# Gate products of one trunk layer as seven half-size block products in place of eight, with weight sums on VectorE

**Profiler page.** One profiled execution on the slowest core, in us unless ns is written; L12 is line 12 of the kernel. 1 busy time (PEld: TensorE's weight loads), 2 busy tenths in 40 slices (PEclk: granted clock), 3 DMA queues, 4 the chain that ended last, 5 costly groups with the idle time before them and its releaser, 6 DMA issues.

```text
span 2253.8 us, 18543 instructions
## 1 busy us (share of the span) xinstructions
PE 2133.0 (95%) x8126; PEld 1032.7 (46%) x8126; DVE 787.0 (35%) x1074; ACT 141.2 (6%) x294; POOL 64.9 (3%) x104
## 2 busy tenths in 40 slices
PE   6999999999999999999999899999999999989887
PEld 3455455556555555555444543333333333322222
DVE  4220466557736576700124422221221222221114
ACT  2112300000000000000010100000000000000000
POOL 1010010010000010000100000000000000000001
PEclk8999999999999999999999899999999999999999
DMA  9982046642267565663898499999999999999993
GB/s 350 395 325 105 8 165 224 200 127 94 85 251 260 205 219 206 228 227 112 339 352 334 165 386 436 428 432 431 430 432 431 431 431 431 427 430 432 430 429 137
DMA packets 146347, 673.95 MB, mean 299 GB/s; under 512 B 6881, under 2 KB 83387, under 8 KB 122137
## 3 DMA queue, kind: packets, MB, share of 16 engines
q1 hardware_dynamic: 140386, 653.16, 72.9%
q0 software_dynamic: 5392, 19.53, 2.3%
q10 hardware_dynamic: 488, 0.08, 0.0%
HBM read 666.22 MB, written 6.52 MB: 298 GB/s over the span
## 4 chain that ended last, share of the span: by engine, by line
PE 77%; DMA 17%; DVE 4%; SPq 1%; issue 0%; ACT 0%; DVEq 0%; ACTq 0%
PE ps L809 15%; DMA ring<-in_w_up_dram 13%; PE ps L1017 12%; PE ps L1051 8%; PE ps L1217 7%; PE ps L824 7%; PE ps L839 7%; DMA ring<-in_w_gate_dram 4%; PE ps L739 3%; PE ps L611 2%; PE ps L576 1%; PE ps L942 1%; PE ps L623 1%; PE ps L959 1%; PE ps L943 1%; DMA ring<-in_w_ada_dram 1%
## 5 line engine op out<-in xcount | busy, mean ns | idle before, releaser
L1017 PE MATMUL ps<-ring,arena 128*64 128x512 f32 (+1 forms) x2048 | 467.8, 602 | 43.5 <-DMA ring<-in_w_gate_dram 30.2
L809 PE MATMUL ps<-arena,ring 128*128 128x384 f32 x1024 | 331.9, 486 | 0.0
L1017 PEld LDWEIGHTS ps<-ring,arena 128*64 128x64 f32 (+1 forms) x2048 | 145.0, 137 | 353.8 <-issue 285.8
L1472 DVE SCALAR_TENSOR_TENSOR arena<-ring,arena 128x2048 f32<-128x2048 f32 x120 | 282.2, 2352 | 54.0 <-DMA ring<-in_w_ada_dram 48.9
L809 PEld LDWEIGHTS ps<-arena,ring 128*128 128x128 f32 x1024 | 194.3, 190 | 137.5 <-issue 2.6
L1962 DVE TENSOR_TENSOR arena<-ps,arena 128x512 f32<-128x512 f32 x180 | 115.9, 686 | 397.0 <-PE ps L959 397.0
L1051 PE MATMUL ps<-ring,arena 128*64 128x512 f32 x1024 | 226.3, 598 | 6.7 <-DMA ring<-in_w_down_dram 5.7
L839 PE MATMUL ps<-ring,arena 128*128 128x512 f32 x384 | 169.9, 602 | 3.1 <-DVE arena L1777 3.1
L824 PE MATMUL ps<-arena,ring 128*128 128x384 f32 x512 | 166.4, 486 | 0.0
L1217 PE MATMUL ps<-arena,ring 128*128 128x384 f32 x512 | 165.6, 486 | 0.0
L1051 PEld LDWEIGHTS ps<-ring,arena 128*64 128x64 f32 x1024 | 72.4, 137 | 148.4 <-issue 136.8
(11 more groups left out here) (316 smaller groups left out, 1353.2 us busy)
## 6 DMA issues: line engine op xcount, KB each, us to landing
ring<-in_w_gate_dram SPq DMA_DIRECT2D x30, 4096.0 KB, 20.4
ring<-in_w_up_dram SPq DMA_DIRECT2D x30, 4096.0 KB, 21.7
ring<-in_w_down_dram SPq DMA_DIRECT2D x28, 4096.0 KB, 20.7
ring<-in_w_ada_dram SPq DMA_DIRECT2D x32, 2048.0 KB, 13.8
ring<-in_w_in_dram SPq DMA_DIRECT2D x29, 2048.0 KB, 8.4
ring<-in_w_out_dram SPq DMA_DIRECT2D x24, 2048.0 KB, 11.6
ring<-in_w_ada_dram SPq DMA_DIRECT2D x32, 1024.0 KB, 18.0
ring<-in_w_down_dram SPq DMA_DIRECT2D x8, 2048.0 KB, 15.7
```

Of the source, the lines that this page charges most:

```text
L809: mm = pe.matmul(ps[j][:, 0:NT], w[:, k, j * P:(j + 1) * P], hT[:, k, :], start=(k == 0), stop=(k == KD - 1))
L1017: mm = pe.matmul(ps[j // 4][64 * half:64 * half + m, :], xe_w[g % 2][:, c0:c0 + m], w[:, k4, half * 512:(half + 1) * 512], start=(k == 0), ...
L1472: ins = dve.scalar_tensor_tensor(sums[:, c, :], w[:, j, :], col, sums[:, c, :], ALU.mult, ALU.add)
```

**Timings so far.**

| | before |
|---|---|
| median of 3 runs | 2258.91 us (2254.43 to 2259.28) |
| span of the profiled execution (its own time) | 2253.8 us |
| TensorE matmul busy (PE) | 2133.0 us, 95% |
| TensorE weight load busy (PEld) | 1032.7 us, 46% |
| VectorE busy (DVE) | 787.0 us, 35% |
| ScalarE busy (ACT) | 141.2 us, 6% |
| GpSimd busy (POOL) | 64.9 us, 3% |
| DMA | 673.95 MB, mean 299 GB/s |

**Task.**

```python
def adaln_mod(cond, w_ada, b_ada):
    mod = (jax.nn.silu(cond) @ w_ada + b_ada)[..., None, :]
    return jnp.split(mod, N_MOD, axis=-1)        # six vectors of 2048
...
def token_mixer(h, p, ctx_kv_c, ctx_k_rope):     # h: tokens x 2048
    proj = h @ p['w_in']
    q_c, kv_c, k_r, hy_in, g_a, g_b = jnp.split(proj, IN_SPLITS, axis=-1)   # g_a, g_b: 2048 wide
    ...
    merged = jax.nn.sigmoid(g_a) * (attn @ p['w_o_mla']) + jax.nn.sigmoid(g_b) * (hy @ p['w_o_hy'])
    return merged @ p['w_out'], c_kv, k_rope
...
def trunk_layer(x, mods, p, ctx_kv_c, ctx_k_rope):
    shift1, scale1, gate1, shift2, scale2, gate2 = mods
    mix, c_kv, k_rope = token_mixer(x * (1 + scale1) + shift1, p, ctx_kv_c, ctx_k_rope)
    x = layer_norm(ALPHA * x + gate1 * mix, p['ln1_g'], p['ln1_b'])
    ffn = expert_choice_ffn(x * (1 + scale2) + shift2, p)
    x = layer_norm(ALPHA * x + gate2 * ffn, p['ln2_g'], p['ln2_b'])
```

**Patch.** A gate slot holds 2048 x 256 weights. Cut at half the depth and at half the output columns they are a 2 x 2 of blocks, and `hT`, cut at half the depth and half the tokens, is another. Before, their product is eight block products (as two runs of full depth with 384 columns). The change makes it from seven products of 8 matmuls with 192 columns, in Winograd's form of Strassen's scheme: four sums of the weight blocks for each slot (VectorE, `weight_mix`, one of them in place), four sums of the tokens once (GpSimd, `token_mix`, one in place), and sums of the products, partly by accumulation in PSUM with copies by ScalarE between (`gate_copies`) and partly by VectorE (`gate_11`, `gate_12`, `gate_22`). The sums need room: in the gate stage the ring has three slots, for `ga`, `gb` and `o`; the fourth slot holds two buffers of the modulation weights, which come in 48 pieces of 1 MB, issued by GpSimd; the fifth and sixth hold the sums. The first loads of `w_out` go to slots in the order of the ring again, so four of the six wait for the last gate block, the last output block or the last modulation piece. The renamed semaphores in the diff join old ones and are left out here, as is the bookkeeping that replaces `n % RING` by a table of places.

```diff
-GATE_ADA = (4, 4, 4, 4, 4, 4, 0, 0)
+GATE_ADA = ((2, 2, 3), (2, 2, 3), (2, 0, 3), (2, 2, 3), (2, 2, 2), (1, 2, 3), (2, 2, 3), (2, 1, 0))
+HALF = NT // 2
...
-    rest = [("ada", m, k) for m in (2, 3, 4, 5) for k in range(8)]
+    rest = [("ada", 2, k) for k in range(8)]
...
-        out += [rest.pop(0) for _ in range(GATE_ADA[b])]
...
+    N_GATE = stream.index(("ga", 0, 0))
+    place_of = [n % RING if n < N_GATE else (n - N_GATE) % 3 if n < N_OUT else (n - N_OUT) % RING
+                for n in range(N_ALL)]
+    turn_of = [place_of[:n].count(place_of[n]) for n in range(N_ALL)]
...
-        sig = view(Y, 2, 2, NT)
-        gsum = view(Y + 4 * NT, 2, NT)
+        sig_a = [view(Y + 4 * NT * i, 2, NT) for i in range(2)]
+        sig_b = view(Y + 2 * NT, 2, NT)
+        p5_copy = view(Y + 3840, HALF)
+
+
+        ada_buf = ring[:, 3, :].rearrange("p (a n) -> p a n", a=2)
+        spare_slots = ring[:, 4:6, :].rearrange("p a b -> p (a b)")
+
+        def cut(off, width):
+            return spare_slots[:, off:off + 8 * width].rearrange("p (k n) -> p k n", k=8)
+
+        tok_3, tok_2, tok_4 = cut(0, HALF), cut(1536, HALF), cut(3072, HALF)
+        mix_2, mix_3, mix_4 = cut(4608, P), cut(5632, P), cut(6656, P)
+        h_11, h_12 = hT[:, 0:8, 0:HALF], hT[:, 0:8, HALF:NT]
+        h_21, h_22 = hT[:, 8:KD, 0:HALF], hT[:, 8:KD, HALF:NT]
+        tok_1 = h_12
...
+        def quarters(n):
+
+            w = slot(n, KD, 256)
+            return w[:, 0:8, 0:P], w[:, 8:KD, 0:P], w[:, 0:8, P:256], w[:, 8:KD, P:256]
...
+                if j == 3:
+                    sp.wait_ge(S["ada_used"], 48)
+                if j in (4, 5):
+                    through(sp, stream.index(("gb", 0, 7)))
...
+            def token_mix(out, a, b, op, n):
+
+                pool.tensor_tensor(out, a, b, op).then_inc(S["tok_done"], 1)
+                pool.wait_ge(S["tok_done"], n)
+
+            def load_ada(i):
+
+                if i < 2:
+                    through(pool, stream.index(("x0", 0, 3)))
+                else:
+                    pool.wait_ge(S["ada_used"], i - 1)
+                m, k = 3 + i // 16, i % 16
+                pool.dma_start(ada_buf[:, i % 2, :], w_ada_v[:, k, m * D:(m + 1) * D]).then_inc(ada_full[i % 2], 16)
+
+            for n in range(N_GATE):
+                if place_of[n] in (4, 5) and n + RING >= N_GATE:
+                    through(pool, n)
+            pool.wait_ge(S["mod_lat"], KD)
+            pool.wait_ge(S["mod_ctx"], KD)
+            token_mix(tok_3, h_22, h_12, ALU.subtract, 1)
+            token_mix(tok_2, tok_3, h_11, ALU.add, 2)
+            token_mix(tok_4, h_21, tok_2, ALU.subtract, 3)
+            through(pool, stream.index(("x0", 0, 3)))
+            token_mix(tok_1, h_12, h_11, ALU.subtract, 4)
+            load_ada(0)
+            load_ada(1)
...
+            for i in range(2, 18):
+                load_ada(i)
...
+            def product(out, w, x, start):
+
+                for k in range(8):
+                    mm = pe.matmul(out, w[:, k, :], x[:, k, :], start=(start and k == 0), stop=(k == 7),
+                                   skip_group_check=not start)
+                return mm
+
+            def gate(v, sums_after):
+
+                n = gate_slot(v)
+                r1, rw, rz = ps[v % 2][:, 0:HALF], ps[2][:, 0:HALF], ps[3][:, 0:HALF]
+                a_11, a_12, mix_1, a_22 = quarters(n)
+                arrive(n)
+                if v >= 2:
+                    pe.wait_ge(S["c21_done"], v - 1)
+                product(r1, a_11, h_11, True).then_inc(S["prod_ps"], 1)
+                if v:
+                    pe.wait_ge(S["join_done"], 3 * v - 2)
+                product(rw, a_12, h_21, True).then_inc(S["prod_ps"], 1)
+                pe.wait_ge(S["tok_done"], 3)
+                pe.wait_ge(S["mix_done"], 4 * v + 2)
+                pe.wait_ge(S["part_cp"], 4 * v + 1)
+                product(r1, mix_2, tok_2, False).then_inc(S["prod_ps"], 1)
+                if sums_after:
+                    pe.wait_ge(S["c21_done"], v)
+                    ada_sum(sums_after, (v + 1) % 2)
+                pe.wait_ge(S["tok_done"], 4)
+                if v:
+                    pe.wait_ge(S["join_done"], 3 * v - 0)
+                product(rz, mix_1, tok_1, True).then_inc(S["prod_ps"], 1)
+                pe.wait_ge(S["mix_done"], 4 * v + 3)
+                pe.wait_ge(S["part_cp"], 4 * v + 2)
+                product(r1, mix_3, tok_3, False).then_inc(S["prod_ps"], 1)
+                pe.wait_ge(S["mix_done"], 4 * v + 4)
+                pe.wait_ge(S["part_cp"], 4 * v + 3)
+                product(rz, mix_4, h_22, False).then_inc(S["prod_ps"], 1)
+                pe.wait_ge(S["part_cp"], 4 * v + 4)
+                release(product(r1, a_22, tok_4, False), n)
+
             def gates():
 
                 pe.wait_ge(S["y_done"], 8)
                 for b in range(8):
-                    if b in (2, 4, 6):
-                        ada_sum(2 + b // 2, 2)
-                    for g, kind in enumerate(("ga", "gb")):
-                        n = stream.index((kind, 0, b))
-                        arrive(n)
-                        w = slot(n, KD, 256)
-                        for j in range(2):
-                            i = 4 * b + 2 * g + j
-                            if i >= 2:
-                                pe.wait_ge(S["sig_done"], i - 1)
-                            for k in range(KD):
-                                mm = pe.matmul(ps[j][:, 0:NT], w[:, k, j * P:(j + 1) * P],
-                                               hT[:, k, :], start=(k == 0), stop=(k == KD - 1))
-                            if j == 0:
-                                mm.then_inc(S["gate_ps"], 1)
-                        release(mm, n)
+                    if b == 3:
+                        pe.wait_ge(S["ada_rows"], 4)
+                    gate(2 * b, 4 if b == 5 else 0)
+                    if b == 5:
+                        pe.wait_ge(S["ada_rows"], 5)
+                    gate(2 * b + 1, 0)
+                    if b in (2, 7):
+                        pe.wait_ge(S["c21_done"], 2 * b + 1)
+                        ada_sum(3 if b == 2 else 5, 0)
                     n = stream.index(("o", 0, b))
                     arrive(n)
                     if b:
@@ -825,6 +927,7 @@
                                                w[:, half, k, j * P:(j + 1) * P], src[:, k, :],
                                                start=(k == 0), stop=(k == 7))
                     release(mm, n)
+                pe.wait_ge(S["ada_rows"], 6)
...
+            def gate_copies(v):
+
+                sums, r1, rz = gate_sums(v), ps[v % 2][:, 0:HALF], ps[3][:, 0:HALF]
+                free = v // 2 if v % 2 else v // 2 - 1
+                if free > 0:
+                    act.wait_ge(S["mrg_done"], 2 * free)
+                act.wait_ge(S["prod_ps"], 6 * v + 1)
+                act.activation(sums[:, 0, 0:HALF], r1, ACT.Copy).then_inc(S["part_cp"], 1)
+                act.wait_ge(S["prod_ps"], 6 * v + 3)
+                act.activation(sums[:, 0, HALF:NT], r1, ACT.Copy).then_inc(S["part_cp"], 1)
+                act.wait_ge(S["prod_ps"], 6 * v + 4)
+                if v:
+                    act.wait_ge(S["join_done"], 3 * v - 1)
+                act.activation(p5_copy, rz, ACT.Copy).then_inc(S["part_cp"], 1)
+                act.wait_ge(S["prod_ps"], 6 * v + 5)
+                act.activation(sums[:, 1, HALF:NT], r1, ACT.Copy).then_inc(S["part_cp"], 1)
+                through(act, gate_slot(v))
+                act.activation(sums[:, 1, 0:HALF], r1, ACT.Sigmoid).then_inc(S["c21_done"], 1)
+
+            def gate_sigmoids(v):
+
+                sums = gate_sums(v)
+                act.wait_ge(S["join_done"], 3 * v + 3)
+                act.activation(sums[:, 0, :], sums[:, 0, :], ACT.Sigmoid).then_inc(S["sig_done"], 1)
+                act.activation(sums[:, 1, HALF:NT], sums[:, 1, HALF:NT], ACT.Sigmoid).then_inc(S["sig_done"], 1)
+
             for b in range(8):
-                for g, kind in enumerate(("ga", "gb")):
-                    if g == 0 and b:
-                        act.wait_ge(S["mrg_done"], 2 * b)
-                    for j in range(2):
-                        if j == 0:
-                            act.wait_ge(S["gate_ps"], 2 * b + g + 1)
-                        else:
-                            through(act, stream.index((kind, 0, b)))
-                        act.activation(sig[:, g, j, :], ps[j][:, 0:NT], ACT.Sigmoid).then_inc(S["sig_done"], 1)
+                gate_copies(2 * b)
+                gate_copies(2 * b + 1)
+                gate_sigmoids(2 * b)
+                gate_sigmoids(2 * b + 1)
...
+            def ada_half(i):
+
+                m, k = 3 + i // 16, i % 16
+                if k == 0 and i:
+                    dve.wait_ge(S["ada_ps"], m - 2)
+                dve.wait_ge(ada_full[i % 2], 16 * (i // 2 + 1))
+                w = ada_buf[:, i % 2, :]
+                for c in range(2):
```

(194 more changed lines are left out.)

50 lines of the change are left out of this document (26 added, 24 removed).

**Predicted.** The prediction took TensorE as the limit in the gate stage. From 2258.9 us it took off 37 for the gates and added 7 for losses, giving 2229 us, between 2215 and 2250.

**After the run.**

| | before | after |
|---|---|---|
| median of 4 runs each | 2256.81 us | 2240.04 us (2236.57 to 2243.19) |
| span of the profiled execution | 2253.8 us | 2235.4 us |
| PE busy | 2133.0 us | 2100.3 us |
| PEld busy | 1032.7 us | 1130.3 us |
| DVE busy | 787.0 us | 886.5 us |

A forecast was written before the change was run, and what follows sets the result against it.

The forecast's parts named there:

- Seven products save about 37 us: Gate stage: 112 records of 192 columns replace 64 of 384; a slot takes 18.4 us for 20.7, sixteen slots save about 37.
- the weight load is a floor: Gate matmuls: 192 columns would step in an estimated 0.164 us, above the floor that the weight load sets.
- VectorE can carry the weight sums: Gate stage: sums of about 1.25 us, about 16 us of VectorE a slot under TensorE's 18.4; few steady waits.
- The strongest rival: Gate stage: late modulation halves delay weight sums, TensorE waits 4 us or more a slot, giving 2290 us; slower had 0.10.
- The first weight sums cost about 4 us: Ahead of the gates: four weight sums precede a short convolution on VectorE whose bank TensorE wants, costing about 4 us.
- Three late loads of output weights cost about 3 us: Behind the gates: with three weight slots, three more output-weight loads start only when gates end, perhaps 3 us of waits.
- The expert stage moves forward whole: Expert stage: it should move forward whole; no separate size was given.

**Why the prediction was right on the gate stage and too high in its gain.**

The kernel became 16.8 us faster, 2240.04 us for 2256.81, and the two profiled executions are 18.4 us apart. The gate stage gave 37.5 us of this, 9.6 us were lost again ahead of it and 9.0 us behind it; the other stages differ by 0.5 us in sum. The forecast had the gain of the gate stage right and put the two losses at 7 us together; they came to 18.6 us, which is nearly the whole distance from the predicted 2229 us. With the work moved that made these two losses, and the same seven products, the kernel took 2220.5 us.

**Seven products save about 37 us: right.** The step from matmuls of 128 columns (0.111 us a record) and 384 columns (0.324 us) to 192 held: 0.1625 us a record was measured for 0.164 estimated. The gate stage went from 504.7 to 467.2 us, almost without a gap. For a weight load the Trainium skill, "TensorE: Matmul & The Clock Gate", section "LDWEIGHTS (loading the stationary operand)", gives the columns divided by 1.2 in ns, which is an estimated 107 ns for 128 columns. The 0.111 us that 128 columns step in, with new weights for each record, agree with that. That the weight load is a floor, as the forecast said, no run here shows: the step at 192 columns is in proportion to the columns, and the 190 ns that the profile gives for one load are longer than this step, so by the profile the loads overlap.

**VectorE can carry the weight sums: right.** A sum took 1.22 us. In the gate stage TensorE waited for VectorE three times, 0.7 us in all, around a change of modulation vector. The strongest rival, late modulation pieces that delay the weight sums by 4 us or more a slot, did not happen: a piece of 1 MB landed in 5.1 us (median), and VectorE waited 15.9 us for them in the whole stage, where it had waited 65.9 us before the change.

**The first weight sums cost about 4 us: the place was right, the size was not.** The loss ahead of the gates was 9.6 us. The 5.0 us of the four sums stood on VectorE before the short convolution that frees a PSUM bank for TensorE, which waited 4.06 us, as the forecast had it. Two things were left out. Behind the wait the granted clock was 0.50 for about 6 us, which made 64 matmul records take 23.9 us instead of 20.8. And GpSimd's token sums held up VectorE, whose operation took 2.73 to 2.82 us for 0.62, so that TensorE waited another 2.37 us. With these weight sums behind the next convolutions, the stage fell from 121.3 to 113.9 us and the time to 2233.7 us; with the token sums moved alone, it fell to 118.7 us, too little to be seen in the total (2239.8 us).

**Three late loads of output weights cost about 3 us: right in kind, three times too small.** The loss behind the gates was 9.0 us: waits of 5.63 and 1.38 us for output weights, and about 3 us of matmuls at clock 0.50 behind the first, less about 1 us because the low clock behind the wait for the last merge was shorter than before the change. The estimate counted the late loads and left out the order in which SyncE's queue issues them: the load whose slot is freed last, by the last output block, was issued third, and three loads whose slots were free some 23 us or more earlier stood behind it. With that one load issued sixth, the waits were gone and the kernel took 2229.7 us.

**The expert stage moves forward whole: right**, to 1.2 us (972.3 us before, 973.5 after; 974.6 with all three pieces of work moved).

**What to carry to other kernels.**

A product scheme with fewer, smaller matmuls pays in full if the smaller matmul still steps in proportion to its columns; a narrow matmul that is already in the trace tells that beforehand. The losses come where the new stage meets its neighbours: each instruction put into an engine's fixed order ahead of the stage, and each buffer taken away behind it, is to be followed to the next thing that TensorE waits for. Where slots come free in another order than a queue issues its loads, reorder the issue: one line gave back about 9 us of the output stage here.

**What the runs showed of the hardware that was not expected.**

VectorE's operation with two inputs from SBUF (384 elements) took 2.73 to 2.82 us instead of 0.62 us while GpSimd ran a two-input sum of 3.5 us; the operations between, which read PSUM, kept their 0.35 and 0.47 us. Each of the three slow operations ended 0.41 to 0.43 us after the GpSimd sum beside it, so it looks like a block until that sum ends and not like a slowdown. The Trainium skill, "SBUF — State Buffer", section "Who interferes with whom", states that a VectorE instruction with two SBUF inputs contends with a GpSimd instruction that reads SBUF. The trace agrees: the operation took 0.62 us again with the token sums moved to a later time.

A wait of TensorE can cost more than its length when the clock falls behind it: waits of 4.06 and 5.63 us were followed by about 6 us at a granted clock of 0.50, some 3 us more each. That loss changes from one execution to the next. Behind the same wait of 4.06 us the 64 records took 23.9 us in the changed kernel, 23.6 us with the token sums made later and 22.5 us with the output loads reordered, for 20.8 us at full clock. Behind the wait of 2.37 us the clock stayed at 1.00. The wait of 3.10 to 3.15 us for the last merge was followed by a low clock in five of the six profiles, that before the change and that with all three moves among them, and by 1.00 only in the one with the output loads alone reordered. So neither the length of a wait nor the order of the loads settles it; what does was not tried.
